# Sparse attention of a decoder trunk: from one-head to two-head units, with a masked row minimum

## The chip, the cores and the metric

The kernel runs on one core of a Trainium2 chip. The metric is the device time in microseconds (us) of one execution. TensorE multiplies (its weight loads are listed apart, as PEld), VectorE (DVE), ScalarE (ACT) and GpSimd (POOL) work elementwise, SyncE (SP) issues DMAs. All data here are float32.

## The reference, cut to what matters

The program is a two-layer decoder trunk: an RWKV-7 layer, then a layer of sparse attention with experts. 512 tokens, width 1024. The change concerns the attention of the second layer, with 16 heads of 64 in 4 key groups:

```python
def attend_chunk(args):
    s = jnp.einsum('bgrqd,bgnd->bgrqn', q_c, k_cmp) * scale
    p_cmp = masked_softmax(s, cmp_end[None, :] <= t[:, None])
    o_cmp = jnp.einsum('bgrqn,bgnd->bgrqd', p_cmp.astype(v_cmp.dtype), v_cmp)
    ...
    s = jnp.einsum('bgrqd,bgqkd->bgrqk', qr_c, k_sel) * scale
    p = masked_softmax(s, (key_pos <= t[None, None, :, None])[:, :, None])
    o_slc = jnp.einsum('bgrqk,bgqkd->bgrqd', p.astype(v_sel.dtype), v_sel)
    ...
    s = jnp.einsum('bgrqd,bgkd->bgrqk', qr_c, kw) * scale
    p = masked_softmax(s, wmask)
    o_win = jnp.einsum('bgrqk,bgkd->bgrqd', p.astype(vw.dtype), vw)
    o = g_c[..., 0:1] * o_cmp + g_c[..., 1:2] * o_slc + g_c[..., 2:3] * o_win
```

With 512 tokens all eight blocks are selected and the window covers everything, so the selected and the window branch are both plain causal attention over 512 keys, with different keys and values. The compressed branch looks at 31 pooled keys. Three gates weight the three results.

## The kernel before, in words

The program runs its phases one after the other, with a barrier between them. `phase_kv_q` makes queries, keys and values; `phase_compress` pools keys and values (its last steps: value products L1316 on TensorE and a copy L1348 on VectorE); `phase_attend` is the attention; then comes the output projection (L806).

In `phase_attend` features lie on partitions, 128 of them, which is two heads: a pair f (0 to 7) has head e=0 on partitions 0 to 63 and head e=1 on 64 to 127. A **unit** is one head and one branch b (selected or window), four units to a pair. The queries are cut into four tiles of 128 (m = 0 to 3); causally, tile m sees 128(m+1) keys. The tiles are worked on in three **items**: tiles 0 and 1, tile 2, tile 3. For each unit:

- scores, L1452 on TensorE: 64 rows by 128 columns of the array, 128 to 512 keys wide, into one of four PSUM banks;
- VectorE adds the causal mask to the diagonal block in place (L1618), takes the row maximum (L1622) and multiplies it by the negated scale (L1626);
- ScalarE makes the exponential from PSUM to SBUF, with the row sum as accumulator output (L1552);
- VectorE: reciprocal of the sums (L1633), times the gate (L1635), and the probabilities scaled by it (L1640);
- TensorE transposes the 128 by 128 blocks (L1471), ScalarE evacuates them (L1570);
- values, L1482 on TensorE: 128 rows by 64 columns, accumulating in bank 7, on partitions 0 to 63 or 64 to 127 by head. ScalarE stores them (L1576).

The compressed branch runs once for each pair, with scores L1501, softmax on VectorE (L1647 to L1671) and ScalarE (L1581), transposes L1509, evacuations L1588 and value products L1491.

The pairs run in loops on every engine, so the operands' places must not depend on the pair: GpSimd copies each pair's queries to a fixed place (L1436), SyncE copies keys and values by DMA every four pairs (L1414 to L1422). The order is written out by hand, each engine's queue is in order, and semaphores tie them together. On TensorE, for one pair:

```python
                compressed_scores(f)
                scores(f, 1)
                turn(f, 0)
                scores(f, 2)
                values(f, 0)
                turn_compressed(f)
                scores(f, 3)
                turn(f, 1)
                compressed_values(f, 0)
                values(f, 1)
                turn(f, 2)
```

A float32 product of the program is two instructions in the trace (two weight loads and two passes); a transpose is one.

Of the kernel before, what the change touches and what calls it, by code (L numbers as in the profile page):

```python
# [8 lines left out]
F32 = mybir.dt.float32  # L9
# [51 lines left out]
class Core:  # L61


    def __init__(self, nc, ctx, io):
# [5 lines left out]
        self.bank = [ctx.enter_context(nc.psum_tensor(f"bank{i}", [P, 512], F32)) for i in range(8)]  # L70
# [1079 lines left out]
def phase_kv_q(k, XT, nxt):  # L1150
# [25 lines left out]
    with nc.Block() as block:  # L1176
# [94 lines left out]
def phase_compress(k, nxt):  # L1271
# [18 lines left out]
    vc = k.region(8, R8_VC, 256)[0:CMPW, :]  # L1290

    with nc.Block() as block:
# [7 lines left out]
        def _(pe):  # L1300
# [13 lines left out]
            for q in range(NKV):  # L1314
                for h in range(2):
                    last = pe.matmul(k.bank[6][0:NCMP, q * DH:(q + 1) * DH], g[:, 2 + h, q * NCMP:(q + 1) * NCMP],  # L1316
                                     w2v[:, h, :], start=h == 0, stop=h == 1)
            last.then_inc(s["values"], 1)

        @block.vector  # L1320
        def _(dve):
# [25 lines left out]
            dve.wait_ge(s["values"], 1)  # L1347
            dve.tensor_copy(vc[0:NCMP, :], k.bank[6][0:NCMP, 0:256]).then_inc(s["out"], 1)  # L1348
# [7 lines left out]
def phase_attend(k):  # L1356
# [10 lines left out]
    A = 17  # L1367
    s = {n: k.sem("att_" + n) for n in (
        "keys_ok", "values_ok", "q_in", "cs", "cadd", "cmax", "csub", "cexp", "czero", "ctotal", "cguard", "crec", "ccoef", "cnorm",
        "cturn", "cevac", "cout", "scores", "masked", "max", "neg", "exp", "turn", "evac", "out",  # L1370
        "rec", "coef", "norm", "stored")}
    keys_in, values_in = k.sem("att_keys_in"), k.sem("att_values_in")
# [7 lines left out]
    vc = k.region(8, R8_VC, 256)[0:CMPW, :]  # L1380
# [3 lines left out]
    Qn, Qr, K2 = k.region(6, 0, T), k.region(6, T, T), [k.region(6, 3328 - T, T), k.region(4, 1536, T)]  # L1384
    Kc = k.region(6, 3328, CMPW)
    Pc = k.region(6, 3392, 256).rearrange("p (e m n) -> p e m n", e=2, m=MT)
    Pc8 = k.region(6, 3392, 256).rearrange("p (i n) -> p i n", i=8)
    V2 = k.region(4, 0, 1024).rearrange("p (b e m c) -> p b e m c", b=2, e=2, m=MT)
    Vc = k.region(4, 1024, 2 * DH)[0:CMPW, :]
    prob = [k.region(6, 1024, 1280), k.slots[1][:, 4096:5376]]  # L1390
    pcT = k.slots[0][0:CMPW, 4096:5120].rearrange("p (i t) -> p i t", i=8)
    PT = [k.region(0, 2048 * i, 2048).rearrange("p (m t) -> p m t", m=MT) for i in range(2)]
    stat = k.region(6, 3904, 64)
    c8 = [stat[:, 8 * i:8 * i + 8] for i in range(3)]
    mx, sm, cf = ([stat[:, 24 + 8 * i + 4 * b:28 + 8 * i + 4 * b] for b in range(2)] for i in range(3))
# [3 lines left out]
    tiles_up_to = [2, 3, 4]  # L1399
    units = [(e, b) for e in range(2) for b in range(2)]  # L1400
    score_bank = lambda u, i: (3 * u + i) % 4
    score_col = lambda m: P if m == 1 else 0

    with nc.Block() as block:
        @block.sync
        def _(sp):
            for each in s.values():
                sp.sem_inc(each, A)
            flat = lambda x, i: x[:, ds(i, 1), :].rearrange("p a t -> p (a t)")
            with sp.Fori(0, 2) as a:  # L1410
                sp.wait_ge(s["scores"], 48 * a + A)
                sp.wait_ge(s["cs"], 8 * a + A)
# [854 lines left out]
```

## Time and profile before

| | |
|---|---|
| median of 3 runs | 2848.85 us (2848.59 to 2850.70) |
| span of the profiled execution, first to last instruction | 2847.0 us |
| attention stage, from the last copy of the compression to the start of the output projection | 1506.77 to 1806.08 |
| whole span: TensorE busy | 2532.2 us (89%) |
| whole span: VectorE, ScalarE, GpSimd busy | 1543.7, 1176.9, 283.4 us |

Times inside the program are microseconds from the start of the span. Busy is the time in which an engine has an instruction at work; TensorE's granted clock is 1.00 at 2.4 GHz and 0.50 at 1.2 GHz. Matmuls are pipelined, and an instruction's duration contains its way through the array, so the next one starts before it ends. The profiled execution's own time is its span and what lies around it; the median of the runs is 1.85 us over that span. Idle time is put down to the instruction whose semaphore came last.

### The profile page before, as it was taken

Reading aid. Unit: us, or ns where it says so; the run is one execution under the profiler, and the core shown is the slowest. Engines: PE = TensorE matmul, PEld = TensorE weight load, DVE = VectorE, ACT = ScalarE, POOL = GpSimd, SP = SyncE. Lnnn points to the kernel's source line nnn. Section 1 sums busy time; section 2 is a strip of 40 time slices with the busy share of each in tenths; the row PEclk is TensorE's granted clock in tenths of the full one; section 3 lists DMA queues with packets and bytes.
Section 4 is the critical chain, followed back from the end, with each engine's and each line's share of the span. In section 5 each row is a group of like instructions: output and inputs, shape, how many; then the busy total and the mean of one; then the engine's idle time right before and its main releaser. Section 6 shows DMA issues by size and latency. Waiting matters only on the chain. (4 is left out here: it accounts for less than half of the span.)

```text
span 2847.0 us, 40120 instructions
## 1 busy us (share of the span) xinstructions
PE 2532.2 (89%) x13225; PEld 1875.5 (66%) x13225; DVE 1543.7 (54%) x2442; ACT 1176.9 (41%) x1816; POOL 283.4 (10%) x296
## 2 busy tenths in 40 slices
PE   8994599999889999979998999948999999999939
PEld 3441499999248888834654444437888988888823
DVE  3005755554433443231135666338998998989942
ACT  5104223222114442101003544117888888888820
POOL 0003534242010000010000000020000000000020
PEclk9995799999799999989997888968999999999969
DMA  3200000000202333222231000029999999999931
GB/s 137 89 30 0 1 0 0 0 0 0 111 30 89 98 98 92 80 107 86 89 94 70 0 15 0 1 67 371 356 356 351 363 346 353 367 347 358 345 133 67
DMA packets 103056, 391.21 MB, mean 137 GB/s; under 512 B 16096, under 2 KB 16672, under 8 KB 98848
## 3 DMA queue, kind: packets, MB, share of 16 engines
q1 hardware_dynamic: 97088, 370.11, 36.1%
q0 software_dynamic: 5920, 20.46, 2.0%
q8 instruction: 30, 0.49, 0.1%
q14 instruction: 18, 0.15, 0.0%
HBM read 374.20 MB, written 12.07 MB: 136 GB/s over the span
## 5 line engine op out<-in xcount | busy, mean ns | idle before, releaser
L2012 DVE TENSOR_TENSOR moe_lo<-moe_raw,moe_hi 128x1024 fp32r<-128x1024 f32 x506 | 605.2, 1221 | 85.8 <-ACT moe_hi L1966 83.9
L1966 ACT ACTIVATE moe_hi<-moe_raw 128x1024 fp32r<-128x1024 f32 x506 | 532.6, 1059 | 126.4 <-PE bank L1957 64.5
L1939 PE MATMUL bank<-moe_hi,moe_gh 128*128 128x256 f32 x1320 | 376.4, 285 | 24.5 <-DVE moe_h L2021 16.1
L1940 PE MATMUL bank<-moe_lo,moe_gh 128*128 128x256 f32 x1320 | 372.0, 282 | 0.0
L1941 PE MATMUL bank<-moe_hi,moe_gl 128*128 128x256 f32 x1320 | 371.7, 282 | 0.0
L1939 PEld LDWEIGHTS bank<-moe_hi,moe_gh 128*128 128x128 f32 x1320 | 249.8, 189 | 31.3 <-DVE moe_h L2021 21.8
L1940 PEld LDWEIGHTS bank<-moe_lo,moe_gh 128*128 128x128 f32 x1320 | 249.8, 189 | 0.6
L1941 PEld LDWEIGHTS bank<-moe_hi,moe_gl 128*128 128x128 f32 x1320 | 250.0, 189 | 0.0
L999 DVE TENSOR_TENSOR ffn_lo<-ffn_raw,ffn_hi 128x1024 fp32r<-128x1024 f32 x66 | 80.9, 1225 | 205.9 <-ACT ffn_hi L970 205.9
L460 PE MATMUL bank<-slot_a 128*128 128x128 f32 (+1 forms) x1216 | 161.6, 278 | 0.0
L970 ACT ACTIVATE ffn_hi<-ffn_raw 128x1024 fp32r<-128x1024 f32 x66 | 70.0, 1061 | 192.9 <-PE bank L946 103.5
L460 PEld LDWEIGHTS bank<-slot_a 128*128 128x128 f32 x1216 | 146.4, 192 | 4.6
L944 PE MATMUL bank<-ffn_xh,ffn_hi 128*128 128x512 f32 x352 | 137.8, 392 | 8.2 <-DVE ffn_xl L1005 8.2
L945 PE MATMUL bank<-ffn_xh,ffn_lo 128*128 128x512 f32 x352 | 137.6, 391 | 0.0
L946 PE MATMUL bank<-ffn_xl,ffn_hi 128*128 128x512 f32 x352 | 137.4, 390 | 0.0
L646 ACT ACTIVATE arena_a<-bank 128x512 f32<-128x512 f32 (+1 forms) x96 | 53.0, 562 | 171.8 <-PE bank L460 171.8
L1452 PE MATMUL bank<-arena_b 64*128 64x128 f32 (+3 forms) x256 | 106.6, 561 | 15.3 <-ACT arena_b L1552 8.7
L1233 PE MATMUL bank<-arena_b,slot_b 128*128 128x512 f32 x256 | 110.4, 592 | 1.6 <-PEq L104 1.6
L248 PE MATMUL bank<-arena_a,slot_a 128*128 128x512 f32 x256 | 110.2, 592 | 0.0
L1957 PE MATMUL bank<-moe_hi,moe_th 128*128 128x512 f32 x330 | 105.2, 400 | 0.0
L1957 PE MATMUL bank<-moe_lo,moe_th 128*128 128x512 f32 x330 | 103.8, 395 | 0.0
L1957 PE MATMUL bank<-moe_hi,moe_tl 128*128 128x512 f32 x330 | 103.8, 395 | 0.0
(330 smaller groups left out, 4347.4 us busy)
## 6 DMA issues: line engine op xcount, KB each, us to landing
moe_raw<-in_m_up SPq DMA_DIRECT2D x341, 512.0 KB, 5.8
moe_raw<-in_m_down SPq DMA_DIRECT2D x165, 512.0 KB, 6.6
ffn_raw<-in_w_up SPq DMA_DIRECT2D x44, 512.0 KB, 3.6
slot_a<-in_w_rkv SPq DMA_DIRECT2D x6, 2048.0 KB, 7.5
ffn_raw<-in_w_down SPq DMA_DIRECT2D x22, 512.0 KB, 3.5
rows_y<-moe_y POOLq DMA_DIRECT2D x15, 512.0 KB, 6.6
slot_b<-in_w_kv SPq DMA_DIRECT2D x6, 1024.0 KB, 4.9
slot_a<-in_w_o_a SPq DMA_DIRECT2D x2, 2048.0 KB, 11.0
```

What stands on the lines that cost most here:

```text
L248: last = pe.matmul(k.bank[n % 8][0:a.shape[1], :], a, b, start=i == 0, stop=i == len(lhs) - 1)
L460: last = pe.matmul(bank[:, q, 0:width] if width == P else bank[:, q, :], a(q), b(q), start=i == 0, stop=i == len(terms) - 1)
L944: pe.matmul(bank, hi[half][:, w], xh[:, kk, :], start=kk == 0, stop=False)
L945: pe.matmul(bank, lo[half][:, w], xh[:, kk, :], start=False, stop=False)
L946: last = pe.matmul(bank, hi[half][:, w], xl[:, kk, :], start=False, stop=kk == KT - 1)
L1233: last = pe.matmul(bank[:, :], w[:, kk, o * P:(o + 1) * P], XT[:, kk, :], start=kk == 0, stop=kk == KT - 1)
L1939: pe.matmul(out, gh[:, cols], wh[:, w], start=first, stop=False)
L1940: pe.matmul(out, gh[:, cols], wl[:, w], start=False, stop=False)
L1941: last = pe.matmul(out, gl[:, cols], wh[:, w], start=False, stop=end)
L1957: last = pe.matmul(k.bank[2 + i][:, :], a[:, cols], w[u % RING][:, i * 512:(i + 1) * 512], start=x == 0 and a is th and w is hi, stop=x == ...
L1966: act.activation(hi[u % RING][:, :], raw[u % RING][:, :], ACT.Copy).then_inc(s["hi"], 1)
L2012: dve.tensor_tensor(lo[u % RING][:, :], raw[u % RING][:, :], f32(hi[u % RING][:, :]), ALU.subtract).then_inc(s["lo"], 1)
```

## The change

The unit becomes two heads and one branch: 16 units, with the pairs, the three items and the tile widths as before. What changes:

- **PSUM** is one tensor of eight banks. Three pairs of banks hold scores or transposes of both heads (head e in the pair's bank e), banks 6 and 7 hold the outputs of even and odd pairs.
- **Scores and values alternate** between head 0 and head 1, product by product (L1429, L1460 of the changed kernel).
- **Row minimum.** The queries are evacuated with the factor -SCALE, so scores come out negated and scaled. VectorE's `tensor_tensor_reduce` (L1584) adds a mask (0, and a large value where the causal mask hides a key) from PSUM to SBUF and gives the row minimum in one instruction of the program; ScalarE then computes exp(minimum - x) in place in SBUF.
- **Wide evacuations**: ScalarE takes the transposes of both heads in one instruction, 256 to 1024 elements a partition, and stores a pair in one.
- **Compressed branch in two batches** of four pairs. `phase_compress` makes the pooled values four times, on partitions 32j to 32j+30, so that each pair of a batch finds its own copy.
- **No loops and no copies**: the code is written out for all units, the key, value and query copies are gone, and the semaphores' offset with them.
- The order by hand is new; VectorE works one unit ahead with the minima.

```diff
@@ phase_kv_q, ScalarE
-                act.activation(d, k.bank[t % 4][:, 0:d.shape[1]], ACT.Copy).then_inc(s["free"], 1)
+                act.activation(d, k.bank[t % 4][:, 0:d.shape[1]], ACT.Copy,
+                               scale=-SCALE if t >= 16 else 1.0).then_inc(s["free"], 1)
@@ phase_compress, TensorE
-            for q in range(NKV):
-                for h in range(2):
-                    last = pe.matmul(k.bank[6][0:NCMP, q * DH:(q + 1) * DH], g[:, 2 + h, q * NCMP:(q + 1) * NCMP],
-                                     w2v[:, h, :], start=h == 0, stop=h == 1)
-            last.then_inc(s["values"], 1)
+            for j in range(NQ):
+                for q in range(NKV):
+                    for h in range(2):
+                        last = pe.matmul(k.bank[6][32 * j:32 * j + NCMP, q * DH:(q + 1) * DH],
+                                         g[:, 2 + h, q * NCMP:(q + 1) * NCMP], w2v[:, h, :], start=h == 0, stop=h == 1)
+                last.then_inc(s["values"], 1)
@@ phase_attend, TensorE
+            def scores(u, i):
+                f, b = u // 2, u % 2
...
+                for m in items[i]:
+                    for e in range(2):
+                        rows = slice(64 * e, 64 * e + 64)
+                        last = pe.matmul(pair[score_pair[i]][:, e, col[m]:col[m] + width[m]],
+                                         qr[rows, f, m * P:(m + 1) * P], keys[b][rows, f // NQ, 0:width[m]],
                                          start=True, stop=True)
...
+            def values(u):
+                f, b = u // 2, u % 2
+                pe.wait_ge(s["evac"], 4 * u + 4)
...
                 for kb in range(MT):
+                    for e in range(2):
+                        c = (2 * (f // NQ) + e) * DH
+                        last = pe.matmul(out[f % 2][64 * e:64 * e + 64, kb * P:T], vals[b][:, kb, c:c + DH],
+                                         PT[u % 2][:, e, kb, kb * P:T], start=b == 0 and kb == 0, stop=False)
...
+            for u in range(U):
+                if u + 1 < U:
+                    scores(u + 1, 0)
+                turn(u, 0)
+                if u + 1 < U:
+                    scores(u + 1, 1)
+                turn(u, 1)
+                if u in first_at:
+                    compressed_scores(u, first_at[u])
+                if u in turn_at:
+                    turn_compressed(u, turn_at[u])
+                if u:
+                    values(u - 1)
+                if u >= 3 and u % 2 == 1:
+                    compressed_values((u - 3) // 2)
+                if u + 1 < U:
+                    scores(u + 1, 2)
+                turn(u, 2)
@@ phase_attend, VectorE
-                            dve.tensor_tensor(diag, diag, causal, ALU.add).then_inc(s["masked"], 1)
-                            dve.wait_ge(s["masked"], n)
-                            for m in tiles:
-                                col = score_col(m)
-                                dve.tensor_reduce(mx[u % 2][:, m:m + 1], bank[:, col:col + width[m]], AX.X,
-                                                  ALU.max).then_inc(s["max"], 1)
...
+                        dve.tensor_tensor_reduce(
+                            prob[u % 2][e][:, at_p[m]:at_p[m] + width[m]],
+                            pair[score_pair[i]][:, e, col[m]:col[m] + width[m]], mask[:, T - width[m]:T], 1.0, 3e38,
+                            ALU.add, ALU.min, low[u % 2][:, 4 * e + m:4 * e + m + 1]).then_inc(s["lowest"], 1)
...
+            for u in range(U):
+                if u + 1 < U:
+                    lowest(u + 1, 0)
+                coefficients(u)
+                normalise(u, 0)
+                if u + 1 < U:
+                    lowest(u + 1, 1)
+                normalise(u, 1)
+                if u in first_at:
+                    compressed_add(first_at[u])
+                if u + 1 < U:
+                    lowest(u + 1, 2)
+                normalise(u, 2)
+                if u in first_at:
+                    compressed_shift(first_at[u])
+                if u - 1 in first_at:
+                    compressed_scale(first_at[u - 1])
@@ phase_attend, ScalarE
+                        act.wait_ge(s["lowest"], n)
+                        act.activation(mine, mine, ACT.Exp, bias=low[u % 2][:, 4 * e + m:4 * e + m + 1], scale=-1.0,
+                                       accum_out=total[u % 2][:, 4 * e + m:4 * e + m + 1]).then_inc(s["exp"], 1)
```

On ScalarE the order is: exponentials of the next unit's item 0, evacuation of this unit's item 0, exponentials 1, evacuation 1, exponentials 2, evacuation 2.

TensorE's order before, in the middle of a pair (L1452 scores, L1471 transposes, L1482 values, L1509 transposes of the compressed branch; REGISTER_ALU is loop arithmetic; a row gives the shape of what is written):

```order
845 L1452 MATMUL bank<-arena_b 128x128
846 L1452 MATMUL bank<-arena_b 128x256
...
850 L1452 MATMUL bank<-arena_b 128x512
...
853 L1482 MATMUL bank<-arena_b 64x512
854 L1482 MATMUL bank<-arena_b 64x384
855 L1482 MATMUL bank<-arena_b 64x256
856 L1482 MATMUL bank<-arena_b 64x128
857 L1509 MATMUL bank<-const,arena_b 32x128 x8
```

TensorE's order after, one unit (L1429 scores, L1448 transposes, L1460 values, L1490 transposes of the compressed branch; x2 is head 0 and head 1):

```order
846 L1429 MATMUL bank<-arena_b 128x512 x2
847 L1448 MATMUL bank<-const,slot_b 128x128 x8
848 L1429 MATMUL bank<-arena_b 128x128 x2
849 L1429 MATMUL bank<-arena_b 128x256 x2
850 L1448 MATMUL bank<-const,arena_b 128x128 x6
851 L1429 MATMUL bank<-arena_b 128x384 x2
852 L1448 MATMUL bank<-const,arena_b 128x128 x6
853 L1490 MATMUL bank<-const,arena_b 128x128 x8
854 L1460 MATMUL bank<-arena_b 64x512 x2
855 L1460 MATMUL bank<-arena_b 64x384 x2
856 L1460 MATMUL bank<-arena_b 64x256 x2
857 L1460 MATMUL bank<-arena_b 64x128 x2
```

Before, a whole unit's scores stand together and values follow scores of a later unit; now the scores are in three pieces with a transpose behind each, and the values stand between the last transposes of item 1 and the scores of item 2.

VectorE before, one unit's mask, maxima and negations, then the compressed branch:

```order
388 L1618 TENSOR_TENSOR bank<-bank,const 128x2x128
389 L1622 TENSOR_REDUCE arena_b<-bank 128x1 x2
...
391 L1626 TENSOR_SCALAR arena_b<-arena_b 128x2
...
393 L1618 TENSOR_TENSOR bank<-bank,const 128x128
394 L1622 TENSOR_REDUCE arena_b<-bank 128x1
...
396 L1626 TENSOR_SCALAR arena_b<-arena_b 128x1
```

VectorE after, from the coefficients of one unit to its last scaling (ISA is the minimum, L1584, the row below it, 128x1, its accumulator read; L1593 and L1596 coefficients, L1604 scaling):

```order
455 L1593 RECIPROCAL arena_b<-arena_b 128x8
456 L1596 TENSOR_TENSOR arena_b<-arena_b,small 128x8
457 L1604 TENSOR_SCALAR slot_b<-slot_b,arena_b 128x128 x2
458 L1604 TENSOR_SCALAR slot_b<-slot_b,arena_b 128x256 x2
459 L1584 ISA arena_b<-bank,arena_b 128x384
460 L1584 ISA arena_b 128x1
461 L1584 ISA arena_b<-bank,arena_b 128x384
462 L1584 ISA arena_b 128x1
463 L1604 TENSOR_SCALAR slot_b<-slot_b,arena_b 128x384 x2
464 L1584 ISA arena_b<-bank,arena_b 128x512
465 L1584 ISA arena_b 128x1
...
468 L1604 TENSOR_SCALAR slot_b<-slot_b,arena_b 128x512 x2
```

Before, masks, maxima and negations of a unit are one run; now the next unit's minima are interleaved with this unit's scalings, item by item.

## Rows read from the trace of the kernel before

**Rows 1.** Stretch: length, busy (count) of PE, PEld, DVE, ACT, POOL; clock, DMA.

```profile
1508.60:1805.00 296.40, 273.88 (x1056) 144.69 (x1056) 180.16 (x608) 145.17 (x431) 9.04 (x16) 0.81 0.03 7
```

**Rows 2.** Timeline (start, length, what, idle before): the stage's two ends.

```profile
1506.36 0.41 DVE L1348 COPY arena_b<-bank 31x256 f32<-31x256 f32 x1 [1.38 <-PE bank L1316]
1508.28 1.17 POOL L1436 COPY arena_b<-arena_b 128x512 f32 x2 [266.60 <-SPq L1408]
...
1512.94 4.63 PE L1452 MATMUL bank<-arena_b 64*128 64x128 f32 x8 [6.62 <-SPq L1416]
...
1806.08 24.27 PE L806 MATMUL bank<-slot_b,arena_b 128*128 128x512 f32 x56 [1.03 <-PEq L1404]
```

**Rows 3.** Busy time by stretch, columns as in rows 1: before a fall of the clock and from it to the rise.

```profile
1548.00:1558.50 10.50, 8.48 (x48) 4.85 (x46) 4.78 (x15) 5.57 (x15) 0.00 (x0) 1.00 0.00 0
1558.50:1572.20 13.70, 13.22 (x33) 6.35 (x32) 12.25 (x45) 6.21 (x21) 0.00 (x0) 0.50 0.00 0
```

**Rows 4.** Timeline of TensorE: the same work at clock 0.50, then at 1.00.

```profile
1559.72 2.39 PE L1471 MATMUL bank<-const,arena_b 128*128 128x128 f32 x10 [0.48 <-DVE arena_b L1640]
1562.04 4.91 PE L1452 MATMUL bank<-arena_b 64*128 64x128 f32 x8
1566.89 4.53 PE L1482 MATMUL bank<-arena_b 128*64 128x512 f32 x8
...
1789.13 2.42 PE L1452 MATMUL bank<-arena_b 64*128 64x128 f32 x8
1791.48 1.31 PE L1471 MATMUL bank<-const,slot_b 128*128 128x128 f32 x10
1793.72 2.37 PE L1482 MATMUL bank<-arena_b 128*64 128x512 f32 x8
```

**Rows 5.** Timeline of TensorE where L1501 (upper rows) meets L1452 (lower rows).

```profile
1736.19 0.27 PE L1452 MATMUL bank<-arena_b 64*128 64x128 f32 x1
1736.19 0.27 PE L1501 MATMUL bank<-arena_b 64*128 64x32 f32 x1
1736.30 0.38 PE L1452 MATMUL bank<-arena_b 64*128 64x256 f32 x1
1736.30 0.27 PE L1501 MATMUL bank<-arena_b 64*128 64x32 f32 x1
```

**Rows 6.** Timeline of VectorE: coefficients and scaling of one unit.

```profile
1776.11 0.18 DVE L1633 RECIPROCAL arena_b<-arena_b 128x4 f32<-128x4 f32 x1 [1.49 <-ACT arena_b L1552]
1776.76 1.27 DVE L1640 TENSOR_SCALAR arena_b<-arena_b 128x128 f32<-128x128 f32 x4
```

**Rows 7.** Groups by line and shape (count, busy us, mean ns), near rows for new passes.

```profile
L1618 DVE TENSOR_TENSOR bank<-bank,const 128x128 f32<-128x128 f32 x64 | 19.2, 300 | 0.6 <-PE bank L1452 0.6
L1618 DVE TENSOR_TENSOR bank<-bank,const 128x256 f32<-128x256 f32 x32 | 13.7, 428 | 41.0 <-PE bank L1452 41.0
L1622 DVE TENSOR_REDUCE arena_b<-bank 128x1 f32<-128x384 f32 x32 | 17.8, 557 | 1.1
L1622 DVE TENSOR_REDUCE arena_b<-bank 128x1 f32<-128x512 f32 x32 | 22.1, 692 | 1.1
L2012 DVE TENSOR_TENSOR moe_lo<-moe_raw,moe_hi 128x1024 fp32r<-128x1024 f32 x506 | 605.2, 1221 | 85.8 <-ACT moe_hi L1966 83.9
L361 DVE TENSOR_TENSOR_SCAN slot_a<-const,arena_a 128x512 f32<-128x512 f32 x8 | 10.7, 1336 | 0.0
L1552 ACT ACTIVATION_READ_ACCUMULATOR slot_b<-bank,arena_b 128x1 f32 x64 | 14.6, 228 | 0.0
```

**Rows 8.** Groups by line and shape: ScalarE in the attention stage.

```profile
L1552 ACT ACTIVATE slot_b<-bank,arena_b 128x512 f32<-128x512 f32 x16 | 11.5, 716 | 0.0
L1552 ACT ACTIVATE arena_b<-bank,arena_b 128x128 f32<-128x128 f32 x16 | 5.9, 367 | 24.4 <-DVE arena_b L1626 24.3
```

**Rows 9.** Timeline of TensorE: the value products of the compression.

```profile
1504.40 1.92 PE L1316 MATMUL bank<-small,arena_b 128*31 128x64 f32 x16
```

More of the change, by code:

```diff
@@ L1346, in _ @@
                 dve.tensor_copy(kc[64 * e:64 * e + 64, :, 0:NCMP], keys[64 * e:64 * e + 64, :, e, :]).then_inc(s["out"], 1)
-            dve.wait_ge(s["values"], 1)
-            dve.tensor_copy(vc[0:NCMP, :], k.bank[6][0:NCMP, 0:256]).then_inc(s["out"], 1)
+            dve.wait_ge(s["values"], NQ)
+            for j in range(NQ):
+                each = slice(32 * j, 32 * j + NCMP)
+                dve.tensor_copy(vc[each, :], k.bank[6][each, 0:256]).then_inc(s["out"], 1)
         @block.scalar
@@ L1366, in phase_attend @@
     nc = k.nc
[L1367 to L1372, printed above, removed]
     qn, qr = k.act(2), k.act(3)
@@ L1487, in compressed_values @@
[L1487 to L1498 removed]
+                                last = pe.transpose(pair[turn_pair[i]][:, e, at * P:(at + 1) * P],
+                                                    prob[u % 2][e][:, c:c + P], k.c("ident"))
@@ new lines, in compressed_values, with compressed_scores @@
+            def compressed_values(f):
+                a, r = f // NQ, f % NQ
+                pe.wait_ge(s["cevac"], a + 1)
+                for e in range(2):
+                    c = (2 * a + e) * DH
+                    pe.matmul(out[f % 2][64 * e:64 * e + 64, :], vc[32 * r:32 * r + 32, c:c + DH],
+                              pcT[a][32 * r:32 * r + 32, e, :], start=False, stop=True).then_inc(cvalued[e], 1)
+            def compressed_scores(u, a):
+                pe.wait_ge(s["evac"], 4 * u + moved[0])
+                for m in range(MT):
+                    for r in range(NQ):
+                        for e in range(2):
+                            rows = slice(64 * e, 64 * e + 64)
+                            at = (m * NQ + r) * CMPW
+                            last = pe.matmul(pair[1][:, e, at:at + CMPW], qn[rows, NQ * a + r, m * P:(m + 1) * P],
+                                             kc[rows, a, :], start=True, stop=True)
+                            if (m, r) == (MT - 1, NQ - 1):
+                                last.then_inc(cscored[e], 1)
@@ L1534, in _ @@
-            scores(0, 0)
-            with pe.Fori(0, KT - 1) as f:
-                pair(f, True)
-            pair(KT - 1, False)
+                        last = pe.transpose(pair[1][:, e, m * P:(m + 1) * P],
+                                            Pc[:, e, NQ * m:NQ * m + NQ, :].rearrange("p b n -> p (b n)"), k.c("ident"))
+                last.then_inc(s["cturn"], 1)
+            for i in range(3):
+                scores(0, i)
+            for u in range(U):
[16 more added lines that the diff above has]
+                turn(u, 2)
@@ new lines, in evacuate @@
+            def evacuate(u, i):
+                act.wait_ge(s["turn"], 3 * u + i + 1)
+                if u >= 2:
+                    for e in range(2):
+                        act.wait_ge(valued[e], u - 1)
+                src = pair[turn_pair[i]]
+                if i == 0:
+                    parts = [(PT[u % 2][:, :, 0, 0:2 * P], src[:, :, 0:2 * P]),
+                             (PT[u % 2][:, :, 1, P:2 * P], src[:, :, 2 * P:3 * P])]
+                else:
+                    m = items[i][0]
+                    parts = [(PT[u % 2][:, :, 0:m + 1, m * P:(m + 1) * P],
+                              src[:, :, 0:width[m]].rearrange("p e (k t) -> p e k t", t=P))]
+                for dst, each in parts:
+                    act.activation(dst, each, ACT.Copy).then_inc(s["evac"], 1)
```

391 lines of the change are left out of this document (153 added, 238 removed).

## The prediction

> **What bounds the kernel now.** The change touches one stage, the attention of the second layer, and the end of the stage before it. The first view to read is the table of busy time by stretch [rows 1]: in the stage's 296.4 us the matmul stream is busy 273.88 us, VectorE 180.16, ScalarE 145.17, at a mean granted clock of 0.81. So TensorE is the bound, and nearly all of what it waits for is the start. The timeline of that start [rows 2] shows the last copy of the compression ending at 1506.77, GpSimd starting at 1508.28 and the first score product only at 1512.94, behind SyncE's key copies. The stage is over when the output projection starts at 1806.08: 1506.77 to 1806.08 is 299.3 us. The other time inside it is the clock. TensorE is granted 2.4 GHz in some stretches and 1.2 in others [rows 3]: before a fall of the clock it had been waiting (here 8.48 us busy in 10.50), before the rise it had been packed (13.22 in 13.70); the falls and rises recur through the stage. The stretches at 1.2 GHz cost double for the same products: eight score instructions, four products of one head in two instructions each, take 2.42 us at 2.4 GHz and 4.91 at 1.2; eight value instructions 2.37 and 4.53; ten transposes 1.31 and 2.39 [rows 4].
>
> **What may shrink: products of two heads side by side.** A score product uses 64 of the 128 rows of the array, head 0 the lower 64 and head 1 the upper. Before, they come head by head; now they alternate. The trace has one place where products of both halves meet, at the seam of L1501 and L1452 [rows 5]: at 1736.19 and at 1736.30 an instruction of each half starts in the same hundredth of a microsecond, although L1452 stands behind all of L1501 in the program. So two halves do run at once, and out of each other's order. I take the scores of two heads at the price of one. For the value products, 128 rows by 64 columns for each head, no row shows two column halves at once. Bounds: 2.37 us for both heads (side by side) to 4.74 (one after the other). I take 2.37, because the row halves behave so. By the Trainium skill ("TensorE: Matmul & The Clock Gate", Part 3, packing small matmuls) three column tiles gain 2.38 times, not 3; with that efficiency of 0.79 the pair would cost 3.0 us, an estimate, and the whole forecast would be 10 us later. No run here shows it.
>
> **What may grow: the loop through TensorE and VectorE.** The listing of the changed kernel shows TensorE's order within one unit (two heads, one branch): turn item 2, first scores of the next unit, turn item 0, scores item 1, turn item 1, all values of the unit before, scores item 2. VectorE's order is: minimum of item 0, coefficients, normalise item 0, minimum 1, normalise 1, minimum 2, normalise 2. Each minimum needs the score product that TensorE issues behind a transpose, and that transpose needs the normalisation just ahead on VectorE. So the engines hand over to each other six times a unit, and each idles while the other works. The values lie inside this loop, ahead of scores item 2, so they too are waited for. Before, four single-head units were spread so that TensorE had other work during VectorE's. The unit's time is hence a sum, not a maximum:
> TensorE: values 2.37 + scores 2.42 + two times ten transposes 2 x 1.31 = 7.4 us at 2.4 GHz; 4.53 + 4.91 + 2 x 2.39 = 14.2 at 1.2 [rows 4].
> VectorE, normalisation: eight scalings, 1.27 us for four [rows 6], 2.5. Coefficients: from the start of the reciprocal to the first scaling 0.65 [rows 6], of which 0.5 is in the chain.
> VectorE, minimum: one instruction that adds the mask and takes the row minimum, with an accumulator read behind it, which the listing shows as a second instruction. It replaces mask, maximum and negation (L1618, L1622, L1626). No row shows it. Low end: a plain two-operand pass, 300 ns at 128 columns, 428 at 256, 557 at 384, 692 at 512 [rows 7], the read hidden: 2 x 1.98 = 3.95 us a unit. High end: the two-operand scan, 1336 ns at 512 [rows 7], 1.93 times as long, with a read as long as ScalarE's, 228 ns [rows 7], for each of eight: 7.6 + 1.8 = 9.4 us. I take 3.95, since every two-operand pass from PSUM in the trace stands at that speed.
> Handovers: 0.3 us a unit (from 0.05 us after each).
> Sum: 7.4 + 2.5 + 0.5 + 3.95 + 0.3 = 14.7 us at 2.4 GHz, 21.5 at 1.2; sixteen units 235 and 344 us. ScalarE does not bind: eight exponentials at 367 to 716 ns with their reads and evacuations that are wider but half as many, some 7 us a unit [rows 8], beside the others.
>
> **The compressed branch.** It goes from eight small rounds to two large ones. VectorE, one round: four passes of 512 columns at 692 ns, four of 1024 at 1221 [rows 7], small ones 0.7: 8.3 us, two rounds 16.7. TensorE: scores 2 x 3.5 us (64 instructions in two halves, 0.11 us apart [rows 5]), transposes 2 x 1.05, value products 8 x 0.86: 16 us at 2.4 GHz, 30 at 1.2. About half of both lies beside other work: 16 or 23 us. The stage is then **251 us** with the clock at 2.4 GHz throughout and **367 us** at 1.2 throughout.
>
> **The clock decides between them.** At 2.4 GHz TensorE would work 7.4 us of 14.7 and wait the rest, in pauses of 2 to 3 us behind minimum and normalisation. That is emptier than the stretch ahead of the fall in [rows 3]. But turn 1, values and scores 2 come in one piece, 6 us or so at 1.2 GHz, packed like the stretch ahead of the rise. So I expect a fall and a rise in nearly every unit: 45% of TensorE's work at the lower level, 251 + 0.45 x 116 = 303, and 306 with the first unit, in which no engine has anything else to do. The Trainium skill's same page ("Why this matters for your kernels") asks that TensorE be kept busy without pauses between bursts; by this rule alone the stage would stay at the lower level and the kernel end at about 2925. The rise at the end of the second stretch of [rows 3], speaks against it.
>
> **The edges.** The key and value copies by SyncE and the query copies by GpSimd go: the first product can start when GpSimd could, 1.5 us after the compression instead of 6.2. The stage with its start is 307.5, against 299.3: +8.2. The compression makes its value products four times, one for each 32 partitions: 48 more instructions at 0.12 us (1.92 us for 16) [rows 9] and three more copies of 0.41 us [rows 2], partly overlapping: +5.8 + 1.0. Negating and scaling the queries in their evacuation, and the single PSUM tensor, cost nothing: the instruction was there. Total 8.2 + 6.8 = **+15 us**. The trace's span is 2847.0 us, the median of the runs 2848.85, 1.85 more; I add the change to the median: **2864 us**.
>
> **The rivals.**
> Clock stays up (faster). If less than a third of TensorE's work falls at 1.2 GHz, the stage gains: break-even is 291 us, (291 - 251)/116 = 0.34. At none the kernel takes 2864 - 55 = 2809 us, and in this case I expect 2809 to 2842. For it: two halves at work fill the array as one full product does, and the fall shown came after a stretch with many single halves. Against: the waits are half of a unit, 7.3 us of 14.7.
> Values not side by side (the change does only half of what its name says). The pair costs 2.4 us more a unit at the upper and 4.5 at the lower level: about 50 us, 2914.
> The minimum is slow: 9.4 instead of 3.95 us, sixteen times: +87, 2951.
> Neither product side by side: another 2.4 to 4.9 us a unit, about 2970.
> Lower level throughout: 2925.
>
> **How the numbers follow.** My forecast has 0.44, with a range of its own of 2845 to 2885. Of this 0.06 is faster, 0.09 the same and 0.29 slower; 0.2%, 5.7 us, is about what a measurement of this kernel tells from no change. Clock up 0.25; values in sequence 0.18; slow minimum 0.05; no concurrency 0.04; lower level throughout 0.04. Faster 0.31, the same 0.09, slower 0.60. The range reaches from clock up to values in sequence, 2812 to 2918, and leaves out the last three and the edges of both.
>
> **What would show it.** Right: VectorE's idle time ended by L1429 and TensorE's by L1604, turn about; the busy sum of TensorE and VectorE near the stage's length; L1429 of head 0 and 1 starting together; two clock changes in almost each unit. Wrong: starts of L1460 for the two heads one after the other (values in sequence); minimum at 512 columns far over 0.7 us; a clock that holds 1.00 through the stage; or a stage where VectorE runs without waits, which would mean that the order does not tie the engines as I read it.

## The result, and the profile after

The changed kernel takes **2868.68 us** (median of 4 runs, 2865.99 to 2869.74), the kernel before 2848.72 in the same comparison: a ratio of 1.0063, with a 95% interval of 1.0046 to 1.0080. That is 20 us slower, where 15 were forecast; the time lies in the range given for the likeliest case (2845 to 2885).

First the table of busy time by stretch, for the stage of the changed kernel from the last copy of the compression to the output projection. Columns as in [rows 1].

```profile
1515.64:1823.48 307.84, 198.00 (x1008) 110.63 (x1009) 117.42 (x442) 127.02 (x333) 0.00 (x0) 0.73 0.00 1
```

This row holds the whole case. Against [rows 1], TensorE's busy time fell from 273.88 to 198.00 us and VectorE's from 180.16 to 117.42: together 139 us of work are gone. Yet the stage is not shorter, because the two engines no longer work at the same time. Before, 274 + 180 = 454 us were done in 296, so at least 158 us overlapped. After, 198 + 117 = 315 us take 308, so at least 7 overlap. (The difference is a lower bound, since in some of the time neither works: laid over each other, the two timelines of the changed stage have both engines at work in about 15 us and neither in about 8.) The work was cut, and nearly all of the overlap went with it. The clock fell from 0.81 to 0.73.

The two ends of the stage, from the timeline (start, length, engine, line, work, idle before), answer to [rows 2] and [rows 9]:

```profile
1508.94 4.89 PE L1319 MATMUL bank<-small,arena_b 128*31 128x64 f32 x64
1513.86 1.77 DVE L1353 COPY arena_b<-bank 31x256 f32<-31x256 f32 x4 [4.35 <-PE bank L1319]
1515.96 1.57 PE L1429 MATMUL bank<-arena_b 64*128 64x128 f32 x8 [2.13 <-PEq L1294]
...
1823.48 2.81 PE L807 MATMUL bank<-slot_b,arena_b 128*128 128x512 f32 x6 [1.11 <-PEq L1410]
```

The copies end at 1515.63, the projection starts at 1823.48: 307.85 us, against 299.31 before. The stage accounts for 8.5 us of the 18.9 by which the span grew (2865.9 against 2847.0). The end of the compression gives 4.3: from the first value product to the last copy, 6.69 us instead of 2.37. Another 4.5 lie ahead of L1319 (1508.94 against 1504.40), and 1.5 behind the stage.

The waits, with microseconds in total, times and the longest:

```profile
DVE slot_b L1584 <- PE bank L1429: 85.1, 22, 7.0
DVE arena_b L1584 <- PE bank L1429: 77.2, 22, 8.0
...
PE bank L1448 <- DVE arena_b L1604: 56.4, 24, 5.1
...
PE bank L1448 <- DVE slot_b L1604: 49.4, 22, 5.1
```

VectorE's minimum (L1584) waits 162 us for the scores (L1429), TensorE's transposes (L1448) wait 106 us for the scaling (L1604). How the turns go is seen in the timeline of one unit, TensorE first:

```profile
1671.17 1.54 PE L1448 MATMUL bank<-const,slot_b 128*128 128x128 f32 x6 [5.14 <-DVE slot_b L1604]
1672.65 1.65 PE L1429 MATMUL bank<-arena_b 64*128 64x384 f32 x4
1676.09 1.54 PE L1448 MATMUL bank<-const,slot_b 128*128 128x128 f32 x6 [1.79 <-DVE slot_b L1604]
1677.42 1.91 PE L1490 MATMUL bank<-const,arena_b 128*128 128x128 f32 x8
1679.26 2.68 PE L1460 MATMUL bank<-arena_b 128*64 128x512 f32 x16
1681.88 1.07 PE L1470 MATMUL bank<-arena_b 32*64 32x512 f32 x4
1682.88 1.13 PE L1429 MATMUL bank<-arena_b 64*128 64x512 f32 x4
```

And VectorE in the same stretch:

```profile
1674.33 0.56 DVE L1584 CUSTOM_DVE_ANT_0 arena_b<-bank,arena_b 128x384 f32<-128x384 f32 x1 [3.21 <-PE bank L1429]
1674.81 0.08 DVE L1584 DVE_READ_ACCUMULATOR2_ANT arena_b<- 128x1 f32 x1
1674.81 0.55 DVE L1584 CUSTOM_DVE_ANT_0 arena_b<-bank,arena_b 128x384 f32<-128x384 f32 x1
...
1675.29 0.74 DVE L1604 TENSOR_SCALAR slot_b<-slot_b,arena_b 128x384 f32<-128x384 f32 x2
1684.04 0.69 DVE L1584 CUSTOM_DVE_ANT_0 arena_b<-bank,arena_b 128x512 f32<-128x512 f32 x1 [8.01 <-PE bank L1429]
```

TensorE ends scores 1 at 1674.30, VectorE starts the minimum at 1674.33 and ends the scaling at 1676.03, and TensorE starts the transposes at 1676.09. Then VectorE waits 8.01 us while transposes, values (this unit has a compressed part too, L1490 and L1470) and, last of all, scores 2 pass: it needs only the last. It is the longest of these waits; the mean of the 44 is 3.7 us. The pause of 5.14 us ahead of the first row is long for a like reason: VectorE's passes for the compressed branch lie in it, and in the next unit, without them, it is 2.65.

The clock, from the table by stretch: up, down and up again around this unit, to set beside [rows 3].

```profile
1656.03:1669.68 13.65, 6.20 (x42) 3.39 (x42) 9.14 (x29) 5.45 (x15) 0.00 (x0) 1.00 0.00 0
1669.68:1679.92 10.24, 6.96 (x26) 4.79 (x28) 3.07 (x14) 4.61 (x13) 0.00 (x0) 0.50 0.01 2
1679.92:1686.75 6.83, 4.64 (x29) 1.89 (x26) 2.10 (x6) 1.99 (x5) 0.00 (x0) 1.00 0.00 0
```

Ahead of this fall TensorE had worked 6.20 of 13.65 us, and the fall comes in the pause of 5.14; ahead of the rise 6.96 of 10.24. The stage has fifteen such stretches at 0.50, a first of 3.4 us and fourteen of 6.8 to 23.9 us.

The new minimum by shape (count, busy us, mean ns), with its accumulator read:

```profile
L1584 DVE DVE_READ_ACCUMULATOR2_ANT arena_b<- 128x1 f32 x128 | 10.6, 83 | 0.0
L1584 DVE CUSTOM_DVE_ANT_0 slot_b<-bank,arena_b 128x512 f32<-128x512 f32 x16 | 10.4, 689 | 43.5 <-PE bank L1429 43.5
L1584 DVE CUSTOM_DVE_ANT_0 arena_b<-bank,arena_b 128x128 f32<-128x128 f32 x16 | 4.0, 288 | 12.8 <-PE bank L1429 12.8
```

### The profile page after: what moved, and what is told of

The parts are those of the page before. It is cut to its first block and busy times, and to the rows that moved or that the text cites. A ratio compares the mean times of both kernels' runs of the same rounds, so it can differ in the third digit from the quotient of the medians.

```text
span 2865.9 us, 39038 instructions
## 1 busy us (share of the span) xinstructions
PE 2464.5 (86%) x13225; PEld 1848.0 (64%) x13225; DVE 1481.9 (52%) x2279; ACT 1158.5 (40%) x1717; POOL 272.9 (10%) x280
## 5 line engine op out<-in xcount | busy, mean ns | idle before, releaser
L867 POOL TENSOR_SCALAR small<-small 128x1 f32<-128x1 f32 x16 | 21.0, 1313 | 1202.8 <-DVE small L851 1202.8
```

## The experiments

Stage means: from the end of the last L1353 to the start of the projection. Busy times and the mean granted clock are those of the stage. Ratios are against the kernel before, in the same comparison.

| kernel | median us | ratio (95%) | stage us | TensorE busy | VectorE busy | clock |
|---|---|---|---|---|---|---|
| changed | 2868.68 | 1.0063 (1.0046 to 1.0080) | 307.8 | 198.0 | 117.4 | 0.73 |
| e1 values by head | 2906.22 | 1.0187 (1.0170 to 1.0204) | 348.5 | 240.0 | 117.3 | 0.69 |
| e2 scores in one half | 2921.65 | 1.0250 (1.0232 to 1.0268) | 358.0 | 271.7 | 121.5 | 0.64 |
| e3 values after scores | 2843.23 | 0.9954 (0.9929 to 0.9978) | 284.3 | 203.1 | 117.4 | 0.70 |
| e4 filled pauses | 2824.92 | 0.9905 (0.9888 to 0.9921) | 264.2 | 228.1 | 117.2 | 0.96 |
| e5 VectorE's order | 2779.88 | 0.9744 (0.9728 to 0.9760) | 217.9 | 172.2 | 117.1 | 0.83 |
| e6 e5 and e3 | 2753.30 | 0.9654 (0.9638 to 0.9671) | 190.8 | 162.0 | 117.1 | 0.87 |
| e7 e6, scores 1 early | 2742.13 | 0.9610 (0.9594 to 0.9626) | 183.8 | 155.2 | 116.8 | 0.92 |
| e8 two-step minimum | 2957.27 | 1.0369 (1.0352 to 1.0386) | 395.9 | 223.9 | 177.9 | 0.63 |
| e9 e5, one filler | 2758.99 | 0.9681 (0.9665 to 0.9697) | 198.5 | 167.1 | 117.1 | 0.95 |
| e10 e5, five fillers | 2782.45 | 0.9755 (0.9739 to 0.9771) | 224.4 | 216.0 | 117.2 | 0.98 |
| e11 TensorE's order | 2776.19 | 0.9738 (0.9722 to 0.9755) | 226.3 | 174.6 | 116.1 | 0.83 |
| e12 e7, one filler | 2749.44 | 0.9651 (0.9635 to 0.9667) | 191.3 | 166.4 | 116.6 | 0.94 |

**e1: value products head by head.**

```diff
-                for kb in range(MT):
-                    for e in range(2):
+                for e in range(2):
+                    for kb in range(MT):
```

> The value products of the two heads of a unit no longer alternate: the four of head 0 (array columns 0 to 63) come first, then the four of head 1 (columns 64 to 127). Nothing else is changed. Theory A (they run side by side because they alternate; one after the other they cost twice): sixteen units lose 2.4 us each at 2.4 GHz and 4.5 at 1.2, with the clock as mixed as in the changed kernel about 50 us, so 2918 us, and the 16 value instructions of a unit span about 5 to 7 us instead of 2.7. Theory B (halves pass each other out of order, as at the seam of L1501 and L1452 before, so the order within a unit does not matter): within 8 us of 2869. Theory C (they are not side by side even when they alternate): no change either, but with value instructions of the two heads that never overlap in the trace.

37.5 us slower than the changed kernel. TensorE's timeline of e1, with the values and the scores behind them, and the first of these two stretches in the table by stretch, which has its clock as 1.00:

```profile
1667.07 3.93 PE L1460 MATMUL bank<-arena_b 128*64 128x512 f32 x16
1670.92 1.13 PE L1429 MATMUL bank<-arena_b 64*128 64x512 f32 x4
...
1667.07:1671.00 3.93, 3.93 (x19) 1.88 (x18) 0.00 (x0) 0.81 (x1) 0.00 (x0) 1.00 0.00 0
```

The same sixteen instructions take 2.37 us at clock 1.00 when they alternate, as in the changed kernel at 1733.78:

```profile
1733.78 2.37 PE L1460 MATMUL bank<-arena_b 128*64 128x512 f32 x16
```

So Theory A holds, and B falls as a forecast of the time. A part of B is seen all the same: 3.93 is less than twice 2.37, because head 1's first instruction starts at 1668.627, together with the fifth of head 0's eight (1668.621), ahead of the last three. The start out of order of [rows 5] reaches over the end of a group, not over the whole of it.

That is one reason why the price was 37.5 and not 50: at 2.4 GHz a unit loses 1.56 us (3.93 - 2.37), not 2.4. Over the stage the value lines alone are busy 79.2 us in e1 and 51.5 in the changed kernel, 27.7 more; that is more than 16 x 1.56 = 25, since in both kernels a part of them falls at 1.2 GHz (3.2 us a unit in the changed kernel, 4.9 in e1). The lines of scores and transposes, which are the same in both, add 13.8 us, with the clock of the stage at 0.69 instead of 0.73.

**e2: both heads' scores on the same rows.** It computes the second head's scores from the first head's data.

```diff
-                        rows = slice(64 * e, 64 * e + 64)
+                        rows = slice(0, 64)
```

> Both heads' score products read rows 0 to 63 of the array, so the second head's scores are computed from the first head's queries and keys (the output is not the reference's). The count, size and order of the instructions stay. Theory A (two row halves side by side at the price of one): in one half they come one after the other, +2.4 us a unit at 2.4 GHz and +4.9 at 1.2, about 55 us, 2924 us. Rival (the halves never overlap in the changed kernel): no change, 2869. A middle result would mean that a part of the score products lies beside other work: only the first of each pair is waited for by VectorE.

53 us slower, as Theory A has it (55). At clock 1.00 four score instructions of 512 columns span 1.98 us here (timeline of e2) and 1.13 in the changed kernel, in the row at 1682.88 above:

```profile
1706.87 1.98 PE L1429 MATMUL bank<-arena_b 64*128 64x512 f32 x4
```

**e3: values behind scores 2.**

```diff
                     turn_compressed(u, turn_at[u])
+                if u + 1 < U:
+                    scores(u + 1, 2)
                 if u:
                     values(u - 1)
...
-                if u + 1 < U:
-                    scores(u + 1, 2)
                 turn(u, 2)
```

> The values of the unit before are issued behind the third scores of the next unit instead of ahead of them; the instructions are the same. Theory A (the unit is a chain through TensorE and VectorE, and the values lie in it ahead of the scores that VectorE waits for): they now run beside the third minimum (1.4 us) and the normalisation of item 2 (0.6 us), so a unit loses 2 to 2.7 us: the stage of 308 us becomes 265 to 280, the kernel 2828 to 2840. Rival (the sum of TensorE's work bounds, or the clock falls so much more that the gain is given back): within 8 us of 2869.

25.5 us faster than the changed kernel: the direction of A, but just outside its ranges (stage 284, not 265 to 280; kernel 2843, not 2828 to 2840). The clock went from 0.73 to 0.70 and TensorE's busy time from 198.0 to 203.1 us, which gave a part back. Its seven executions fall into two groups, five at 2843.2 to 2845.3 us with a granted clock of 0.911 to 0.912 over the whole span and two at 2825.2 and 2826.6 with 0.920: the same program, two courses of the clock.

**e4: pauses filled with unread products.** The clock alone is tested: all real work and its order stay.

```diff
             def turn(u, i):
-                pe.wait_ge(s["norm"], 8 * u + seen[i])
+                if i == 0:
+                    pe.wait_ge(s["lowest"], 8 * u + 8)
...
+                for _ in range((3, 1, 1)[i]):
+                    pe.matmul(pair[turn_pair[i]][:, 0, :], k.c("ident"), keys[0][:, 0, :], start=True, stop=True)
+                pe.wait_ge(s["norm"], 8 * u + seen[i])
```

> Products whose results nobody reads are put into TensorE's pauses: each has 128 rows and 512 moving columns, three ahead of the transposes of item 0, one ahead of those of item 1 and of item 2, about 4.5 us a unit at 2.4 GHz, and each goes to a bank that is about to be overwritten. All other work and its order stay. Theory A (the clock falls because TensorE waits, and costs 45% of its work double): the mean granted clock of the stage rises from 0.73 to 0.9 or more and the stage falls from 308 us to about 260 to 275, the kernel to 2820 to 2840, although TensorE has 80 more products of 0.9 us. Theory B (the level does not follow what TensorE does, or the pauses are too short for the added products): the clock stays near 0.73 and the kernel gets slower, up to 16 x 4.5 = 72 us, 2940.

43.8 us **faster** with 80 products more. Busy time of the stage, of all lines and then of the added line (L1443) alone:

```profile
1517.49:1781.72 264.23, 228.07 (x1169) 111.40 (x1169) 117.16 (x442) 126.51 (x333) 0.00 (x0) 0.96 0.00 1
```

```profile
1517.49:1781.72 264.23, 82.91 (x160) 26.85 (x160) 0.96 0.00 1
```

TensorE's own work takes 228.07 - 82.91 = 145.2 us here and 198.0 in the changed kernel. So the clock that fell in the pauses cost some 53 us of TensorE time, and filling them gave 44 back in the stage. (53 is a difference of busy times, in which the ends of the added products lie over the starts of real ones.)

**e5: VectorE's order.**

```diff
-                if u + 1 < U:
-                    lowest(u + 1, 0)
                 coefficients(u)
                 normalise(u, 0)
                 if u + 1 < U:
-                    lowest(u + 1, 1)
+                    lowest(u + 1, 0)
                 normalise(u, 1)
+                if u + 1 < U:
+                    lowest(u + 1, 1)
...
+                normalise(u, 2)
                 if u + 1 < U:
                     lowest(u + 1, 2)
-                normalise(u, 2)
```

> Only VectorE's order within a unit is changed: coefficients, normalise 0, minimum 0 of the next unit, normalise 1, minimum 1, normalise 2, minimum 2, where it was minimum 0, coefficients, normalise 0, minimum 1, normalise 1, minimum 2, normalise 2. TensorE's order and all instructions stay. Theory A (the loop is set by orders that force TensorE and VectorE to take turns): now each minimum runs beside the transposes that the normalisation ahead of it released, and each normalisation beside scores, so most of VectorE's 7 us a unit come off the chain: the stage falls from 308 us to 215 to 260, the kernel to 2776 to 2822. Rival (the order does not matter, TensorE's 198 us at this clock or ScalarE with 127 us bound it, or a clock that falls more gives it back): within 10 us of 2869.

88.8 us faster than the changed kernel and 2.6% faster than the kernel before, with the same instructions. Much of the overlap of the two engines is back: at least 172.2 + 117.1 - 217.9 = 71 us, where the same difference was 7.

**e6 and e7: both orders, then scores 1 ahead of transposes 0 as well.**

```diff
                 if u + 1 < U:
                     scores(u + 1, 0)
-                turn(u, 0)
                 if u + 1 < U:
                     scores(u + 1, 1)
+                turn(u, 0)
                 turn(u, 1)
```

> VectorE's order of the run before together with the values behind the third scores. Theory A: the gains of both orders add up at least in part, since one shortens VectorE's part of the chain and the other TensorE's: stage 180 to 235 us, kernel 2741 to 2797, near the point where TensorE's own work (about 125 us at 2.4 GHz, 198 as the clock stands in the changed kernel) and ScalarE's 127 us bound it. Rival (both remove the same wait): no better than the better of the two alone.

> As the run before, and the second scores of the next unit also go ahead of the transposes of item 0. Theory A (a wait of VectorE for scores is what is left): 5 to 25 us less than with both orders alone. Rival (that wait is gone already): within 6 us of it.

The gains add up in part: 26.6 us more for e6, 11.2 more for e7. e7 is the best of all, **2742.13 us, 3.9% below the kernel before**. Its stage:

```profile
1515.84:1699.59 183.75, 155.15 (x1009) 85.97 (x1009) 116.75 (x443) 121.16 (x333) 0.00 (x0) 0.92 0.00 1
```

The overlap of TensorE and VectorE is at least 88 us, and TensorE is busy 84% of the stage. The two waits that led the changed kernel's list have shrunk from 85.1 and 77.2 to

```profile
DVE slot_b L1584 <- PE bank L1429: 20.7, 14, 3.9
...
DVE arena_b L1584 <- PE bank L1429: 13.9, 14, 4.8
```

**e8: the minimum in two instructions again.**

```diff
-                        dve.tensor_tensor_reduce(
...
-                            ALU.add, ALU.min, low[u % 2][:, 4 * e + m:4 * e + m + 1]).then_inc(s["lowest"], 1)
+                        dve.tensor_tensor(mine, pair[score_pair[i]][:, e, col[m]:col[m] + width[m]],
+                                          mask[:, T - width[m]:T], ALU.add).then_inc(s["masked"], 1)
+                        dve.wait_ge(s["masked"], 8 * u + 2 * m + e + 1)
+                        dve.tensor_reduce(low[u % 2][:, 4 * e + m:4 * e + m + 1], mine, AX.X,
+                                          ALU.min).then_inc(s["lowest"], 1)
```

> The masked row minimum is made by two instructions again: one adds the mask from the PSUM bank into the score tile, the other takes the row minimum of that tile. Everything else is as in the changed kernel. Theory A (VectorE's work lies in the chain, each instruction in full): eight more passes a unit of 0.2 to 0.7 us and eight more handovers within VectorE of 0.1, some 3.5 to 4.5 us a unit, 56 to 72 us in all, 2925 to 2941 us, less what a clock that changes otherwise gives back. Rival (VectorE, 117 us busy in 307, has slack): within 8 us of 2869.

88.6 us slower, beyond the range. The row says why:

```profile
1514.74:1910.68 395.94, 223.87 (x1009) 124.21 (x1009) 177.87 (x443) 135.86 (x333) 0.00 (x0) 0.63 0.00 0
```

VectorE works 60.5 us more, which is the 56 to 72 expected. TensorE, with the same instructions, works 25.9 us more, because its pauses are longer and the clock is at 0.63. The expectation had the clock give something back; it took. Both together are 86 of the stage's 88 us.

**e9 and e10: e5 with fillers**, one a unit, ahead of the transposes of item 0, or five as in e4.

```diff
-                for _ in range((3, 1, 1)[i]):
+                for _ in range((1, 0, 0)[i]):
```

> VectorE's order of e5_vector_order, with one product that nobody reads (128 rows, 512 columns) ahead of the transposes of item 0 in each unit. Theory A (with the new order the clock still falls in the pause ahead of those transposes, and 0.9 us of work in it keeps it up; the pause hides the product): the stage falls from 218 us by 10 to 20, the kernel from 2780 to 2760 to 2770, at a mean clock of the stage of 0.88 or more. Rival (the clock's share is gone with the order, or one product is too little): within 5 us of 2780, or up to 14 us slower if the products are not hidden.

> VectorE's order of e5_vector_order with the five products a unit of e4_filled_pauses. It completes a square: the changed kernel's stage is 308 us, with fillers 264, with the new order 218. Theory A (order and clock are two separate losses, the order shortens pauses and so takes a part of the clock's loss with it): the fillers bring 5 to 25 us here instead of 44, 193 to 213 us, the kernel 2755 to 2775; the difference to 264, some 50 to 70 us, is then the order's share at a clock that stays up. Rival (what the order gained was the clock alone): the stage does not get below 218 and, with 4.5 us of added products a unit in pauses that are no longer there, rises towards 250.

One filler gives 20.9 us (stage 217.9 to 198.5), as A expects; five give nothing (224.4), which A did not expect.

```profile
1516.83:1741.18 224.35, 215.98 (x1168) 112.51 (x1169) 117.15 (x442) 123.25 (x333) 0.00 (x0) 0.98 0.00 1
```

With the clock up, TensorE is busy 216 of 224 us: e10's fillers are no longer in pauses, they are the bound. So order and clock are two losses. With five fillers in both (e4 against e10) the order takes the stage from 264.2 to 224.4, 40 us, although e10 is held up by its fillers. Against e9, where one filler a unit keeps the clock at 0.95, it is 264.2 to 198.5, 66 us. The order's share at a clock that stays up thus lies between 40 and about 66 us; the second is the nearer, if e4's fillers lie mostly in pauses, and its transposes (L1452) do still wait behind them, by its waits:

```profile
PEld bank L1452 <- DVE arena_b L1608: 36.4, 24, 3.2
...
PE bank L1452 <- DVE arena_b L1608: 16.4, 17, 2.4
```

**e11: TensorE's order alone** (the moves of e3 and e7, VectorE as in the changed kernel).

> Only TensorE's order within a unit is changed: scores 0, scores 1, transposes 0, transposes 1, scores 2, values, transposes 2, where it was scores 0, transposes 0, scores 1, transposes 1, values, scores 2, transposes 2. VectorE's order and all instructions stay as in the changed kernel. Theory A (any order that lets the two engines overlap recovers the loss; three handovers of six are gone here too): the values behind scores 2 alone took the stage from 308 to 284 us; with scores 1 early as well it falls to 215 to 255 us, the kernel to 2775 to 2818. Rival (only VectorE's order matters, since its minimum stands ahead of the normalisation): no more than 10 us below the 2843 of e3_values_after_scores.

2776.19 (executions from 2773.96 to 2786.50; the profiled one is the slowest, so the stage of 226.3 us is on the long side). Either engine's order recovers about 90 us by itself, as Theory A has it. It isn't VectorE's order that is wrong, it is the pair of orders.

**e12: e7 with one filler a unit.**

> The kernel of e7_scores_first with one unread product (128 rows, 512 columns) ahead of the transposes of item 0 in each unit. The stage there is 183.4 us at a mean clock of 0.92. Theory A (the clock still costs a part: 8% of the stage below 2.4 GHz, and the pause ahead of transposes 0 holds the product): 3 to 10 us less, 2732 to 2739. Rival (the pause is gone, the product is work in the way): 0 to 14 us more, up to 2756.

7.3 us slower: the rival. Once the pauses are short, a filler is work in the way. TensorE's busy time rises by 11.3 us although the clock goes from 0.92 to 0.94.

## Why the prediction came out as it did

The mechanism was the one forecast. That the sum came within 5 us of the time is in part luck, since terms that were off lay on both sides: in the span the forecast had 1.2 us too much for the start and 2.5 for the compression, 1.5 too little for the rest of the stage, and nothing for 6.0 us outside it. Together that is, but for rounding, the 3.9 us between +15 and the measured +18.9.

- **What bounds the kernel.** TensorE before, the chain through TensorE and VectorE after: the busy sum is 315 for a stage of 308, VectorE's idle time is ended by L1429 and TensorE's by L1604, and e5 and e11 remove the loss by order alone.
- **Scores of two heads at the price of one.** Right: 1.13 us against 1.98 for the same four instructions in one half, both at clock 1.00, and 53 us for the kernel (e2).
- **Values side by side at 2.37.** Right to the hundredth, where the clock is 1.00; over the stage, with the clock as it is, the mean is 3.2 us. It is worth 37.5 us against e1. The rival "values in sequence" was to end at 2914; e1, which makes it come true but for four instructions at the seam, ends at 2906. The Trainium skill ("TensorE: Matmul & The Clock Gate", Part 3) measures 2.38 times for three column tiles; by that efficiency the pair would cost 3.0 us, an estimate. Here the pair takes 2.37, as long as one head alone before ([rows 4]), so the measurement decides against the 3.0.
- **The minimum at a plain pass.** Right: 288 to 689 ns against 300 to 692 in [rows 7], and the read of 83 ns starts before the pass ends, so that two passes of 512 columns start 0.62 us apart. The rival "slow minimum" has no support.
- **The unit's sum, 14.7 us at 2.4 GHz.** In e4, with the clock at 0.96, nine of the fifteen distances from one unit's reciprocal to the next are 14.5 to 15.8 us (of the others two hold the compressed scores and are over 20). In the changed kernel they go from 15.0 to 21.2, and to 25.7 with the compressed scores. The sum is right, but its terms are off against each other. In one unit of the changed kernel that lies at clock 1.00 throughout (transposes 2 at 1776.07 to the next at 1791.62, 15.55 us, 14.5 without the value product of the compressed branch), the three pieces of scores take 0.93, 0.92 and 1.13 us, 2.98 instead of 2.42, and the transposes 2.86 instead of 2.62: each piece ends with its own way through the array. The three minima take 1.11, 0.96 and 1.23 us to the start of the work behind them, 3.3 instead of 3.95.
- **The clock.** Right in kind: fifteen falls and rises in sixteen units. In size, 45% of TensorE's work at the lower level, 0.45 x 116 = 52 us, was forecast. Over the changed stage TensorE is busy 118.9 us in the stretches at 0.50 and 79.1 in those at 1.00; the first is about 59 us of work at 2.4 GHz, an estimate from these figures, so 43%. e4 shows 53 us on TensorE and 44 in the stage, with a clock that is still not quite at 1.00. The pauses were put at 2 to 3 us; the 46 waits of L1448 for L1604 are 2.3 on average, the longest 5.1. The rest, the stage at a clock of 1.00 throughout, was put at 251 plus 3 for the first unit; e4 has 264 at 0.96. The rival "clock stays up" was to end at 2809 to 2842 (its lower end also takes off the 3 us of the first unit, which the clock does not give; without that it is 2812, as in the range), and where fillers force it (e4), the kernel takes 2825. The Trainium skill's same page ("Why this matters for your kernels") asks for no pauses between bursts: e4 and e9 agree on the direction, with 44 and 21 us. But the stage did not stay at the lower level, as that rule alone would have it with 2925: it rose fifteen times.
- **The start.** Mis-sized: 1.5 us put, 0.3 measured (1515.63 to 1515.96). The first product follows directly behind the last copy.
- **The compression.** Mis-sized as well: +5.8 for the products was reckoned from 0.12 us for each; 64 take 4.89 us, 0.076 each, so +3.0. With the copies it is +4.3 instead of +6.8.
- **Missed:** 4.5 us ahead of L1319 and 1.5 behind the stage, for which the sum had no term. Of the 4.5, 2.6 are there at the first product of `phase_kv_q` (1322.05 against 1319.45), ahead of every instruction that the change touches; 1.9 come between it and L1319. In all thirteen traces with the new code, whose instructions up to there are the same, L1319 starts later than the 1504.40 of the kernel before, but from 1506.47 (e12) to 1510.71 (e4). So scatter is 4.2 us wide, and how much of the 4.5 belongs to the change stays open, with one trace of the kernel before.

## What to carry to other kernels

When a change makes two engines' work smaller, add up their busy times and compare the sum with the stage: if they are about equal, the engines take turns. A microsecond more on either then counts in full and more (e8: 60.5 us more on VectorE, 88.6 us of time), and an order that lets them overlap is a gain that no instruction has to be cheaper for. Look in each queue for what the other engine waits for and put it first; here the same instructions in another order turned +0.6% into -3.9%. Products that are to run side by side in two halves of the array should alternate in the queue: the value products did so at 2.37 us a pair, and took 3.93 head by head.

## What was not expected of the hardware

- Work added in TensorE's pauses made the kernel faster: 80 products that keep TensorE busy for 82.9 us, -44 us (e4). The same five a unit brought nothing after the order was mended (e10), and one a unit cost 7 us in the best order (e12).
- VectorE's added passes lowered TensorE's clock: with 60.5 us more on VectorE the stage's clock went from 0.73 to 0.63, and the same TensorE instructions took 25.9 us more (e8).
- One program can have two courses of the clock: 2843 us at 0.912 and 2826 at 0.920 (e3).
- Starting out of order reached over the last four instructions of a group at the seams read here. Between the column halves of e1 and between the row halves of [rows 5], the other half's first instruction starts within 0.01 us of the fourth from the end of the group ahead (1668.627 and 1668.621 in e1, and so in all sixteen units; 1735.975 and 1735.969 before). With eight instructions in a group that saves 0.81 us of twice 2.37; alternating saves all of the second 2.37.
